# Convolution stores issued by ScalarE, two value buffers in the recurrence, and an earlier start of attention's first pairs

### Which function is being tuned?

```python
proj = h @ w_in + b_in          # T = 2048, D = 1024, blocks of 512: na_q k v z, ml_q k v o z, gates
na_out = neighbourhood_attention(na_q, na_k, na_v, rpb) * jax.nn.silu(na_z)
qk = jax.nn.silu(centred_short_conv(jnp.concatenate([ml_q, ml_k], axis=-1), conv_w, conv_b))
mq, mk = jnp.split(qk, 2, axis=-1)
...
def step(carry, inp):           # recurrence over chunks, forward and backward
    C, n, m = carry
    k_c, v_c, a_c, bl_c = inp
    m_new = jnp.maximum(bl_c + m, jnp.max(a_c, axis=-1))
    decay = jnp.exp(bl_c + m - m_new)
    w = jnp.exp(a_c - m_new[..., None])
    C_new = decay[..., None, None] * C + jnp.einsum('bhs,bhse,bhsd->bhed', w, v_c, k_c)
    n_new = decay[..., None] * n + jnp.einsum('bhs,bhsd->bhd', w, k_c)
    return (C_new, n_new, m_new), (C, n, m)
```

### What does the change do?

The stores of the convolutions move from GpSimd's queue to ScalarE's, each right behind its Silu and a wait for it. The recurrence's values get a second buffer, for which the bias row buffer `br` is halved and reloaded between its blocks; SyncE runs the recurrence's loads and stores of unit n+1 in unit n, ahead of the weight loads of n. Some early loads for `Fast` move by a unit. Attention's first two pairs are placed ahead of the product before the last.

```diff
@@ -1472,17 +1473,26 @@
 
                 for i in range(2):
                     w.wait_ge(*out.t_st[i].ge(8))
-                for x, b in enumerate((6, 2)):
-                    e.dma_start(self.br[:, x, :], io["b_in_2"][0, b * W:(b + 1) * W].partition_broadcast(P)).then_inc(*self.row_in.inc())
+                e.dma_start(self.br[:], io["b_in_2"][0, 6 * W:7 * W].partition_broadcast(P)).then_inc(*self.row_in.inc())
                 e.dma_start(self.wgr[:], self.win[:, :, 36 * P:36 * P + 16]).then_inc(*self.wg_in.inc())
-            states.sp(e, w, n)
-            if name == "nv":
-                if m == 0:
-
-                    w.wait_ge(*self.row_step.ge(NT))
-                    e.dma_start(self.br[:, 0, :], io["b_in_2"][0, 7 * W:8 * W].partition_broadcast(P)).then_inc(*self.row_in.inc())
+            for x, b in ((1, 2), (2, 7)):
+                if n + 4 == self.row0[x]:
+
+                    w.wait_ge(*self.row_step.ge(NT * x))
+                    e.dma_start(self.br[:], io["b_in_2"][0, b * W:(b + 1) * W].partition_broadcast(P)).then_inc(*self.row_in.inc())
+            states.sp(e, w, n + 1)
             for x in range(*self.after[n]):
                 self.load(e, w, x)
+
+    def conv_end(self, e, w, n):
+        name, u, tb = self.work[n]
+        i, j, ca = self.convs[n], PLAN[u][1], self.ca[self.convs[n] % 2]
+        left, right = (2 if tb == 0 else 0), (W + 2 if tb == 3 else W)
+        o0 = tb * W - 2 + left
+        w.wait_ge(*self.conv_step.ge(5 * i + 5))
+        e.activation(ca[:, left:right], ca[:, left:right], ACT.Silu).then_inc(*self.conv_out.inc())
+        w.wait_ge(*self.conv_out.last())
+        e.dma_start(self.k.s[name][j * P:(j + 1) * P, o0:o0 + right - left], ca[:, left:right]).then_inc(*self.ca_st[i % 2].inc())
 
     def values_store(self, e, w, n):
         k, m, i = self.k, self.work[n][2], self.stage[n]
@@ -1535,7 +1545,7 @@
             if name in ("mq", "mk"):
                 i = self.convs[n]
                 bcol = (4 if name == "mq" else 5) * 4 + j
-                cu, ca = self.row(i), self.ca[i % 2]
+                cu = self.row(i)
                 w.wait_ge(*self.full.ge(n + 1))
                 if i >= 2:
                     w.wait_ge(*self.conv_step.ge(5 * (i - 1)))
@@ -1548,9 +1558,7 @@
                     self.gw.stored(w)
                     w.wait_ge(*out.modulated.ge(NT))
                 e.activation(cu[:, 4:4 + W], pb, ACT.Identity, bias=bc[:, bcol:bcol + 1]).then_inc(*self.biased.inc())
-                left, right = (2 if tb == 0 else 0), (W + 2 if tb == 3 else W)
-                w.wait_ge(*self.conv_step.ge(5 * i + 5))
-                e.activation(ca[:, left:right], ca[:, left:right], ACT.Silu).then_inc(*self.conv_out.inc())
+                self.conv_end(e, w, n)
             elif name == "nz":
                 i, bcol = self.stage[n], 3 * 4 + j
                 w.wait_ge(*self.full.ge(n + 1))
...
@@ -1621,9 +1629,9 @@
                 i = self.stage[n]
                 w.wait_ge(*self.full.ge(n + 1))
                 x = ROW_BLOCKS.index(name)
-                w.wait_ge(*self.row_in.ge((2, 2, 3)[x]))
+                w.wait_ge(*self.row_in.ge(x + 1))
                 self.buffer_free(w, i)
-                e.tensor_tensor(self.st[i % 2][:], pb, self.br[:, x % 2, :], ALU.add).then_inc(*self.row_step.inc())
+                e.tensor_tensor(self.st[i % 2][:], pb, self.br[:], ALU.add).then_inc(*self.row_step.inc())
             out.tail_dve(e, w, n)
             for x in range(*self.after[n]):
                 self.split_low(e, w, x)
@@ -1639,13 +1647,7 @@
             ts = slice(tb * W, (tb + 1) * W)
             rows = slice(j * P, (j + 1) * P)
             states.pool(e, w, n)
-            if name in ("mq", "mk"):
-                i = self.convs[n]
-                left, right = (2 if tb == 0 else 0), (W + 2 if tb == 3 else W)
-                o0 = tb * W - 2 + left
-                w.wait_ge(*self.conv_out.ge(i + 1))
-                e.dma_start(k.s[name][rows, o0:o0 + right - left], self.ca[i % 2][:, left:right]).then_inc(*self.ca_st[i % 2].inc())
-            elif name in ("nz", "gates", "mv", "mo"):
+            if name in ("nz", "gates", "mv", "mo"):
                 i = self.stage[n]
                 if name == "mv":
                     w.wait_ge(*self.row_step.ge(self.row_at[n]))
             for i in range(2):
                 w.wait_ge(*proj.ca_st[i].ge(16))
             self.unit_load(e, self.r0, 0, 1, self.rx_in)
-        if m in (3, 5, 7, 9, 11, 13):
+        if m == 8:
+            self.quarter_load(e, self.xb[1], 0, self.LEFT[1][1], self.x_in[0])
+        if m in (3, 5, 7, 10, 11, 13):
             w.wait_ge(*proj.full.ge(proj.mo0 + m // 4 * 4 + 4 if m % 4 == 3 else proj.mo0 + m // 4 * 4))
-            self.tokens_load(e, w, 0, {3: 5, 5: 2, 7: 1, 9: 3, 11: 4, 13: 6}[m])
+            self.tokens_load(e, w, 0, {3: 5, 5: 2, 7: 1, 10: 3, 11: 4, 13: 6}[m])
 
     def early_act(self, e, w, m):
         if m in self.early_x:
             self.tokens_high(e, w, *self.early_x[m])
-        if m == 14:
+        if m == 13:
             for j in range(4):
                 self.weights_high(e, w, j)
 
...
@@ -2068,7 +2072,7 @@
             i, q = self.SEQ[j % 14]
             if j + 5 < self.N:
                 self.weights_high(e, w, j + 5)
-            if j == self.N - 1:
+            if j == self.N - 2:
                 att.first_act(e, w)
             if i == 5:
                 w.wait_ge(*self.full.ge(j + 1))
@@ -2747,11 +2751,11 @@
         self.k, self.proj, self.ident = k, proj, ident
 
         self.kC, self.kT = k.at("skC", 168, [P, 4, P]), k.at("skT", 170, [P, 4, P])
-        self.v, self.wv = k.at("sv", 172, [P, 4, P + 1]), k.at("swv", 174.03125, [P, 4, P + 1])
+        self.v, self.wv = [k.at(f"sv{i}", (172, 180.125)[i], [P, 4, P + 1]) for i in range(2)], k.at("swv", 174.03125, [P, 4, P + 1])
         self.state = k.at("state", 176.0625, [P, 4, P + 1])
         b = [proj.banks[i] for i in proj.reserved]
         self.pT, self.pU = b[0], b[1:3]
-        self.k_in, self.v_in, self.kt_in = k.dsem("sk_in"), k.dsem("sv_in"), k.dsems("skt_in", 2)
+        self.k_in, self.v_in, self.kt_in = k.dsem("sk_in"), k.dsems("sv_in", 2), k.dsems("skt_in", 2)
         self.kt_st, self.cd_st = k.dsem("kt_st"), k.dsem("cd_st")
         self.turned, self.kt_out, self.weighed = k.sem("s_turned"), k.sem("kt_out"), k.sem("s_weighed")
         self.product, self.updated = k.sem("s_product"), k.sem("updated")
@@ -2806,9 +2810,9 @@
                     w.wait_ge(*self.product.ge(2 * (self.at(s - 2)[2] + 1)))
                 e.dma_start(self.keys(s)[:], k.kTD[c]).then_inc(*self.kt_in[s % 2].inc())
             if s != NT - 1:
-                if i >= 1:
-                    w.wait_ge(*self.weighed.ge(i))
-                e.dma_start(self.v[:, :, 0:P], k.s["mv"][cs, :].rearrange("t (h e) -> t h e", h=4)).then_inc(*self.v_in.inc())
+                if i >= 2:
+                    w.wait_ge(*self.weighed.ge(i - 1))
+                e.dma_start(self.v[i % 2][:, :, 0:P], k.s["mv"][cs, :].rearrange("t (h e) -> t h e", h=4)).then_inc(*self.v_in[i % 2].inc())
         s -= 2
         if 0 <= s < self.STEPS and s != NT - 1:
             c, d, i = self.at(s)
@@ -2854,15 +2858,16 @@
         s = n - self.s0
         if s == 0:
             self.done(w)
-            e.memset(self.v[:, :, P:P + 1], 1.0).then_inc(*self.g.const.inc())
+            for x in range(2):
+                e.memset(self.v[x][:, :, P:P + 1], 1.0).then_inc(*self.g.const.inc())
             w.wait_ge(*self.g.const.last())
         if 0 <= s < self.STEPS and s != NT - 1:
             c, d, i = self.at(s)
-            w.wait_ge(*self.v_in.ge(i + 1))
+            w.wait_ge(*self.v_in[i % 2].ge(i // 2 + 1))
             if i >= 1:
                 w.wait_ge(*self.product.ge(2 * i))
             wT = self.k.gates_out[0]
-            e.tensor_tensor(self.wv[:], self.v[:], wT[:, 4 * d:4 * d + 4, c:c + 1].to_broadcast([P, 4, P + 1]),
+            e.tensor_tensor(self.wv[:], self.v[i % 2][:], wT[:, 4 * d:4 * d + 4, c:c + 1].to_broadcast([P, 4, P + 1]),
                             ALU.mult).then_inc(*self.weighed.inc())
 
     def pe(self, e, w, n):
```

More of the change, by code:

```diff
@@ L1234, in __init__ @@
         self.ca = [k.at(f"ca{i}", 200.0625 + 2.03125 * i, [P, W + 2]) for i in range(2)]
-        self.br, self.wgr = k.at("br", 178.125, [P, 2, W]), k.at("wgr", 170, [P, KT, 16])
+        self.br, self.wgr = k.at("br", 178.125, [P, W]), k.at("wgr", 170, [P, KT, 16])
         self.wg = k.at("wg", 168, [P, KT, 48], F32R)
@@ L1246, in __init__ @@
         self.conv_u, self.conv_out, self.row_step = k.sem("conv_u"), k.sem("conv_out"), k.sem("row_step")
-        self.st_st, self.ca_st, self.v_st = k.dsems("st_st", 2, "pool"), k.dsems("ca_st", 2, "pool"), k.dsems("v_st", 2)
+        self.st_st, self.ca_st, self.v_st = k.dsems("st_st", 2, "pool"), k.dsems("ca_st", 2), k.dsems("v_st", 2)
         self.cols = [COLUMNS[name] * W + j * P for name, j in PLAN]
```

(3 more changed lines are left out.)

### Where does the old version spend its time?

How to read it: one execution, slowest core, us unless ns; L and a number is a source line. 1 busy time by engine, 2 the same in 40 slices (tenths; PEclk the granted TensorE clock), 3 DMA queues, 4 the chain that set the end, 5 groups by cost and what they waited for, 6 DMA issues and landing times.

```text
span 1884.3 us, 26814 instructions
## 1 busy us (share of the span) xinstructions
PE 1843.5 (98%) x9891; PEld 1517.9 (81%) x9891; DVE 1086.0 (58%) x2229; ACT 692.7 (37%) x1392; POOL 595.1 (32%) x959
## 2 busy tenths in 40 slices
PE   8999999999999999979989999999998999999998
PEld 8888878888888887868878887888886777788887
DVE  6556465775667535563142233566864777776665
ACT  7321111233444432221020111435636667555552
POOL 2112222223642124211211122021214777544442
PEclk9999999999999999989999999999998999999999
DMA  6223142356897667757566668687767776867663
GB/s 195 96 79 118 61 130 82 103 180 232 310 270 250 197 166 164 176 121 195 141 170 201 206 208 271 191 245 232 225 208 237 228 229 228 272 219 240 230 229 112
DMA packets 292302, 360.18 MB, mean 191 GB/s; under 512 B 42950, under 2 KB 202598, under 8 KB 292140
## 3 DMA queue, kind: packets, MB, share of 16 engines
q1 hardware_dynamic: 227180, 231.57, 40.2%
q0 software_dynamic: 40656, 103.83, 18.6%
q10 hardware_dynamic: 24336, 23.08, 3.9%
HBM read 251.34 MB, written 133.75 MB: 204 GB/s over the span
## 4 chain that ended last, share of the span: by engine, by line
PE 47%; DMA 3%; DVE 2%; issue 1%; ACT 1%; POOL 1%; SPq 0%; POOLq 0%; DVEq 0%; ACTq 0%
PE banks L145 8%; PE banks L147 8%; PE banks L146 8%; PE banks L2597 3%; PE banks L2236 3%; PE banks L2237 3%; PE banks L2238 3%; PE banks L2559 3%; PE banks L2579 2%; PE banks L3191 1%; PE banks L2884 1%; PE banks L3193 1%; DMA mzc<-fso 1%; PE banks L3161 1%; PE banks L2580 1%
## 5 line engine op out<-in xcount | busy, mean ns | idle before, releaser
L145 PE MATMUL banks<-hT,wu 128*128 128x512 f32 (+1 forms) x528 | 204.8, 388 | 0.9 <-DVE wu L512 0.6
L147 PE MATMUL banks<-hT,wu 128*128 128x512 f32 (+1 forms) x528 | 202.4, 383 | 0.0
L146 PE MATMUL banks<-hT,wu 128*128 128x512 f32 (+1 forms) x528 | 202.1, 383 | 0.0
L145 PE MATMUL banks<-wub,iT 128*128 128x512 f32 x384 | 155.2, 404 | 12.0 <-ACT cu L1550 11.5
L147 PE MATMUL banks<-wub,iT 128*128 128x512 f32 x384 | 151.6, 395 | 0.0
L146 PE MATMUL banks<-wub,iT 128*128 128x512 f32 x384 | 151.5, 395 | 0.0
L2236 PE MATMUL banks<-fx,ft 128*128 128x512 f32 x336 | 131.0, 390 | 1.5 <-issue 0.8
L2238 PE MATMUL banks<-fx,ft 128*128 128x512 f32 x336 | 130.7, 389 | 0.0
L2237 PE MATMUL banks<-fx,ft 128*128 128x512 f32 x336 | 130.7, 389 | 0.0
L145 PEld LDWEIGHTS banks<-hT,wu 128*128 128x128 f32 x528 | 99.3, 188 | 25.0 <-ACT ub L470 4.3
L147 PEld LDWEIGHTS banks<-hT,wu 128*128 128x128 f32 x528 | 99.2, 188 | 19.9
(11 more groups left out here) (331 smaller groups left out, 4551.9 us busy)
## 6 DMA issues: line engine op xcount, KB each, us to landing
hsum<-hT POOLq DMA_DIRECT2D x16, 1024.0 KB, 12.2
wa<-in_w_ada SPq DMA_DIRECT2D x48, 256.0 KB
iraw<-in_w_in SPq DMA_DIRECT2D x24, 512.0 KB, 5.4
wsum<-in_w_in POOLq DMA_DIRECT2D x18, 512.0 KB, 8.5
fts<-wsum SPq DMA_DIRECT2D x36, 256.0 KB, 3.6
yT<-sg POOLq DMA_DIRECT2D x32, 256.0 KB, 3.4
oraw<-yT SPq DMA_DIRECT2D x32, 256.0 KB, 5.0
xr<-in_x SPq DMA_DIRECT2D x16, 512.0 KB, 4.6
```

What stands on the lines that cost most here:

```text
L145: e.matmul(ps, lh, rh, start=first, stop=False)
L146: e.matmul(ps, lh, rl, start=False, stop=False)
L147: return e.matmul(ps, ll, rh, start=False, stop=last)
```

### What were the times without the change?

| | |
|---|---|
| time before | 1881.7 us median of 3 (1881.04 to 1891.87) |
| profiled execution | 1886.09 us, its span 1884.3 us |
| TensorE busy | 1843.5 us (98%) |
| VectorE, ScalarE, GpSimd busy | 1086.0, 692.7, 595.1 us |
| granted clock, 847 to 852 us | 0.57 |
| granted clock, 967 to 972 us | 0.63 |
| granted clock, 1168 to 1174 us | 0.72 |
| granted clock, 1436 to 1452 us | 0.68 |

### What was predicted before the run?

TensorE, busy 98% of the span, was taken as the bound: idle time 9.7 + 5.2 + 2.6 + 3.5 = 21 us, with slow clock about 24 us in all, so 1881.7 - 24 = 1858 us, range 1849 to 1871.

### What happened to the run time?

The kernel needs nearly the same time, 0.38% more.

The changed kernel takes 1889.35 us (median of 20 runs) beside 1882.11 us for the kernel before (20 runs): a ratio of 1.0038, 95% interval 1.0030 to 1.0047. It is 0.4% slower where 1.3% less was forecast. Its profiled execution took 1889.36 us. That of before, with 1886.09 us, lay 4 us above its own median, so the two profiles differ by less than the medians do.

A forecast was written before the change was run, and what follows sets the result against it.

The forecast's parts named there:

- The convolutions: TensorE's 11.5 us wait for ScalarE's eviction before the recurrence: stores moved to ScalarE's queue were to remove net 9.7 us.
- The first term: Convolution stores land in time from ScalarE's own queue, so VectorE's 13.3 and 4.4 us waits, 17.7 us, leave the chain.
- The second term: Issuing stores in ScalarE's chain costs 0.4 us each with the Silu wait, 8 us for 20 convolutions behind the gates.
- The keys: Recurrence loads issued one unit earlier, ahead of a weight load, take away TensorE's 5.2 us wait for the keys.
- the 1.9 us of slow clock: Slow-clocked TensorE work behind the wait for the keys, 1.9 us by the granted clock, was to come back.
- The state's wait: Two value buffers free the state's store from GpSimd's product: 2.6 us wait goes, and 1.7 us of slow clock behind it.
- Attention's start: First pairs one product sooner, exponentials and inverses off the last product's end: 3.5 of 4.6 us of waits go.
- The way to the other side: If a store's issue holds ScalarE 2 us, 20 convolutions add 40 us against 17.7 removed; kernel ends about 1889 us.

### Why was the prediction wrong?

**The main cause was not in the sum.** The forecast was 1858 us, a gain of 24; the kernel came out at 1889.35 beside 1882.11 us. Issuing the recurrence's transfers one unit earlier was priced only by the waits that it removes; what it does to the weight loads behind them in SyncE's queue was put at nothing. It puts the state's store, which waits for the state update of the same unit, ahead of the next weight load in SyncE's queue. That update stands behind the split of the previous weights in VectorE's queue. Load, two splits, update and store so became a ring of 8.5 to 8.8 us per unit, where TensorE needs 6.35 us; TensorE ran dry, 2.2 us for a state update and 6.0 us for weights, and went on at little more than half clock (granted 0.54 from 1110 to 1117 us). With that order alone put back, the changed kernel took 1877.75 beside 1880.71 us of before (ratio 0.9986); against 1.0038 for the whole change the order costs 9.8 us. And the state's store one unit earlier, alone in the kernel before, took 1892.97 us (ratio 1.0063), with a wait of 7.7 us for weights.

The Trainium skill ("DMA: Bandwidth & Descriptors", "Anatomy of one DMA — SWDGE (gpsimd) path") says that a semaphore wait happens on the issuing sequencer before the transfer is dispatched, and not in the DMA engines. The trace of the kernel after agrees for SyncE: in each of three turns the store goes out 0.02 to 0.03 us after the state update ends, and the weight load follows it by 0.37 us (1085.75 and 1086.12, 1094.26 and 1094.63, 1103.08 and 1103.45).

**The convolutions: 9.7 us forecast, nothing gained.** The forecast took 17.7 us of late landings out of a chain that TensorE waits for, and put 8 us of store issues into it. The first term was the one that failed. It held that the stores would land in time from a queue of their own; they landed after 4.0 us (median, 640 to 850 us) from ScalarE's queue and after 3.5 us from GpSimd's before. Waits from 640 to 850 us of the kernel after:

```profile
PE banks L145 <- ACT cu L1560: 12.2, 1, 12.2
...
DVE ca L1617 <- DMA mk<-ca: 9.1, 4, 3.8
...
DVE ca L1617 <- DMA mq<-ca: 4.7, 1, 4.7
```

13.8 us of waits for stores were there still. Part of such a wait costs nothing, since VectorE waits for the next eviction in each cycle anyway; what exceeds that fell from 14 us to 6. From each eviction to the Silu behind it, over the 18 cycles up to the eviction that frees TensorE, it was 99.1 us before and 90.6 after: 8.4 us gained of 17.7. The second term was the issue, set at 0.4 us for each of 20 convolutions. ScalarE's timeline of the kernel after:

```profile
819.13 0.63 ACT L1493 ACTIVATE ca<-ca 128x512 f32<-128x512 f32 x1 [3.76 <-DVE ca L1621]
819.79 0.33 ACTq L1495 DMA_DIRECT2D mq<-ca  x1
820.22 0.69 ACT L1560 ACTIVATE cu<-banks,bc 128x512 f32<-128x512 f32 x1 [0.46 <-ACT ca L1493]
```

From the start of the Silu to that of the next eviction 1.09 us pass, where it was 0.54 (816.70 to 817.24 us before); the shortest cycle grew from 4.97 to 5.54 us. Over the 18 cycles this part of the chain went from 14.9 to 23.9 us, 9.1 us more, near the 8 forecast. Gain and cost cancel: from the first eviction behind the gates to the one that frees TensorE it was 113.9 us before and 114.6 after. With the stores back in GpSimd's queue the changed kernel took 1887.32 us (ratio 1.0040), no different from the change. With GpSimd's 1 MB copies moved out of this stretch as well, TensorE's wait fell from 12.2 to 7.2 us and no further, 4.3 us less than the 11.5 of before. So even with nearly all stores landing in time, the longer cycle leaves most of the wait.

**The keys: 5.2 us forecast, the wait only changed its name.** The keys did come sooner (issued at 944.15 in place of 952.27 us) and TensorE no longer waits for them. The earlier issue brought them in no sooner than a late one did elsewhere: issued at 944.15 us they landed after 11.3 us, and in the changed kernel with the order of before put back, issued at 950.46, after 4.9 us; both landed near 955.4 us, and no wait for them is left in either. The late landings go with GpSimd's 1 MB copies. With such a copy in flight the keys took 13.6 us in the kernel before and 11.3 to 14.4 us in five other profiles; in the two profiles in which none was, 4.2 and 4.9 us. In the kernel before, the copy stood behind a convolution's store in GpSimd's queue and went out 2 us ahead of the keys; with those stores gone from that queue it goes out 10 to 12 us sooner. No run moved this copy alone, so its part is likely but not shown. Its issue in the kernel before, then in the changed kernel with the order put back:

```profile
950.27 1.12 POOL L1882 DMA_DIRECT2D hsum<-hT  x1
```

```profile
938.26 1.12 POOL L1884 DMA_DIRECT2D hsum<-hT  x1
```

Either way little is won, because the next unit's weights were the later of two chains, hidden behind the keys. The chain of waits of the kernel after (start, us, what):

```profile
962.69 0.64 ACT ca L1493
...
963.35 0.33 ACTq L1495
...
963.72 1.06 ACT wub L1431
...
964.81 1.24 DVE wub L1436
...
966.18 0.76 PE banks L145
```

The last split follows the convolution on ScalarE, and TensorE waits 5.7 us for it. It goes on at 966.18 us, where before, after 5.2 us for the keys and 0.5 us for weights, it was 967.46. So the 1.9 us of slow clock counted behind this stall did not come back either: the granted clock was 0.64 from 966 to 971 us, and 0.63 from 967 to 972 us before.

**The state's wait: 2.6 us and 1.7 us of clock forecast, from a wait of one execution.** TensorE waited 2.6 us for a state update in the profile of before, an execution 4 us above the median of its kernel. With attention's start alone changed, the recurrence being that of before, the profile shows no such wait, and the stretch from the last transposition of keys to the last three blocks (`Fast`) takes 128.9 us in place of 133.4. So the gain was counted on a wait that the median need not hold. In the changed kernel, with the ring, that stretch takes 140.5 us.

**Attention's start: 3.5 us forecast, about 2 gained.** Putting attention's first pairs one product earlier worked as forecast, and the size is not clear of the noise. Alone in the kernel before it took 1880.25 beside 1882.27 us (ratio 0.9987, 0.9976 to 0.9998, which is 0.4 to 4.5 us less); its waits fell from 4.6 to 2.6 us.

**The way to the other side.** The prediction named 1889 us as the time if issuing a store with its wait held ScalarE for 2 us. That is the time that came, but by luck: the store added 0.51 to 0.57 us to a cycle, and the loss came from SyncE's queue.

Together: order +9.8 us, attention -2.0, the rest about zero, which makes +7.8 beside the measured +7.2 us. Left open is what the second value buffer is worth by itself, as it was run only together with ScalarE's stores, where both were worth nothing measurable; and whether the early loads of keys and values cost anything without the early store.

### What carries over to other kernels?

When transfers are moved earlier in one queue, list what each of them waits for and what stands behind it: a store that waits for this unit's result holds back every load behind it, and if that load feeds an engine whose queue holds the same result, a ring is closed whose turn must be shorter than the unit of the bottleneck (here 8.5 to 8.8 us against 6.35). A removed wait gains only the distance to the next one that ends there, so follow both chains to the same instruction. A DMA issue put into the serial chain of two engines costs its wait and issue in every cycle (here 9.1 us in 18 cycles), and that is to be set against late landings that occur only a few times.

### What was not expected of the hardware?

A queue of its own did not shield the convolutions' stores from the copies. They landed after 2.5, 3.5 and 10.9 us (least, median, most, 640 to 850 us) from GpSimd's queue in the kernel before, after 2.2, 4.0 and 9.5 us from ScalarE's, and after 2.2, 2.8 and 7.9 us with the large copies moved away. The Trainium skill ("DMA: Bandwidth & Descriptors", "Issuing engines are not separate DMA queues") says that transfers interleave on the same 16 engines whichever engine started them; these landings agree.

An issue of 0.33 us lengthened the cycle by 0.57 us, since ScalarE also waits for the end of its Silu, which it otherwise overlaps with the next eviction: before, a Silu of 0.63 us began at 816.70 us and the next eviction at 817.24.
